# Four weight loads of the output projection moved out of a ring into buffers of a finished stage

### What does this kernel compute?

```python
def _hybrid_mixer(h, w_in, ..., w_branch_ssd, w_branch_gdn, w_out):
    proj = h @ w_in
    z, xbc, dt_raw, qkv, gate, a_raw, b_raw, merge_logits = jnp.split(proj, IN_SPLITS, axis=-1)
    ...
    y = _ssd_chunked(xs, dt, A, bs, cs) + ssd_D[:, None] * xs      # 32 heads in 4 groups
    y_ssd = _group_rmsnorm(y * jax.nn.silu(z), ssd_norm_w)
    ...
    o = _gated_delta_chunked(q, k, v, g, beta)                     # GDN: 16 heads of 128
    y_gdn = _rmsnorm(o, gdn_norm_w) * jax.nn.silu(gate)
    m = jax.nn.sigmoid(gate_ssd) * (y_ssd @ w_branch_ssd) + jax.nn.sigmoid(gate_gdn) * (y_gdn @ w_branch_gdn)
    return m @ w_out

def _peer(h, w_query, sub_keys, expert_down, expert_up):
    q = (h @ w_query).reshape(b, l, PEER_HEADS, 2, PEER_D_KEY)
    # scores against sub_keys, two top-16 choices, 16 of 16384 experts for each of 8 heads
    act = jax.nn.gelu(jnp.einsum("btd,bthkd->bthk", hb, expert_down[ib])) * gb
    return jnp.einsum("bthk,bthkd->btd", act, expert_up[ib])

h = h + _hybrid_mixer(rmsnorm(h), ...)
h = h + _peer(rmsnorm(h), ...)
out = rmsnorm(h)[:, N_META:]
```

### What was edited?

Halves `O_AT // 2 + 2` to `+ 5`, four of the output projection, no longer pass through the ring. They are loaded into four arena buffers, two above the SSD work space and two over the GDN heads' raw inputs, just before the ring's load of half `S_STARTS[0] // 2 + 17`, after a wait for `og_done`. `STREAM` is the ring's order without them, and the slot numbers, the waits of the reader and the slots of the up rows follow it. The semaphore `fin_in` is dropped and its loads counted on `const_in`.

```diff
+EXTRA = [O_AT // 2 + 2 + n for n in range(4)]
+STREAM = [half for half in range(N_HALVES) if half not in EXTRA]
+EXTRA_BEFORE = S_STARTS[0] // 2 + RING + 1
-UP_AT = N_HALVES % RING
+UP_AT = len(STREAM) % RING
...
+        extra = [take(2 * QW) for _ in range(2)]
+        extra += [take(2 * QW, at=raw_at + 2 * QW * n) for n in range(2)]
+        def weights_of(half):
+            return extra[EXTRA.index(half)] if half in EXTRA else ring[:, STREAM.index(half) % RING, :]
...
-            for half in range(N_QUARTERS // 2):
-                if half >= RING:
-                    for q in (2 * (half - RING), 2 * (half - RING) + 1):
+            for at, half in enumerate(STREAM):
+                if half == EXTRA_BEFORE:
+                    sp.wait_ge(K["og_done"], GDN_HEADS)
+                    for n, ahead in enumerate(EXTRA):
+                        sp.dma_start(extra[n], w_d[ahead]).then_inc(K["extra_in"], 16)
+                if at >= RING:
+                    for q in (2 * STREAM[at - RING], 2 * STREAM[at - RING] + 1):
                         sp.wait_ge(K["quarter_done"], q + 1)
-                sp.dma_start(ring[:, half % RING, :], w_d[half]).then_inc(W_IN[half % RING], 16)
+                sp.dma_start(ring[:, at % RING, :], w_d[half]).then_inc(W_IN[at % RING], 16)
...
+            def weights_in(half):
+                if half in EXTRA:
+                    pe.wait_ge(K["extra_in"], 16 * len(EXTRA))
+                else:
+                    at = STREAM.index(half)
+                    pe.wait_ge(W_IN[at % RING], 16 * (at // RING + 1))
...
-                pe.wait_ge(W_IN[half % RING], 16 * (half // RING + 1))
+                weights_in(half)
...
-                    last = mm(out[...], tokens, ring[:, half % RING, at:at + cols],
+                    last = mm(out[...], tokens, weights_of(half)[:, at:at + cols],
```

More of the change, by code:

```diff
@@ L184 @@
 N_HALVES = N_QUARTERS // 2
-UP_AT = N_HALVES % RING
+EXTRA = [O_AT // 2 + 2 + n for n in range(4)]
+STREAM = [half for half in range(N_HALVES) if half not in EXTRA]
+EXTRA_BEFORE = S_STARTS[0] // 2 + RING + 1
+UP_AT = len(STREAM) % RING
 PAIRS = OWN // HALVES_H
-assert UP_AT + 2 * U_RING <= RING
+assert UP_AT % 2 == 0 and 2 * U_RING <= RING and EXTRA_BEFORE < EXTRA[0] and EXTRA[-1] < N_HALVES - RING
 CONST = {}
@@ L307, in build @@
         early_sums = take(4 * P)
+        extra = [take(2 * QW) for _ in range(2)]
+        assert top[0] <= group_at
+        extra += [take(2 * QW, at=raw_at + 2 * QW * n) for n in range(2)]
+        assert top[0] <= head_at
+        def weights_of(half):
+            return extra[EXTRA.index(half)] if half in EXTRA else ring[:, STREAM.index(half) % RING, :]
+        top[0] = group_at
         assert top[0] <= group_at
@@ L338, in build @@
         assert top[0] <= raw_at + 256
-        up_rows = ring[:, UP_AT:UP_AT + 2 * U_RING, :].rearrange("p (s a) n -> p s (a n)", a=2)
+        up_rows = [ring[:, (UP_AT + 2 * u) % RING:(UP_AT + 2 * u) % RING + 2, :].rearrange("p a n -> p (a n)")
+                   for u in range(U_RING)]
         hf_hl = rounded("hf_hl", D_MODEL, at=head_at)
@@ L357, in build @@
             s_tap c_tap s_silu s_xt s_cb s_xc s_near_done s_w s_y s_yd
-            y_part y_ss y_std
+            y_part y_ss y_std extra_in
             m_part h_in h2_done f_part hf_ps hf_hi hf_lo sc_ps
@@ L362, in build @@
             expert_done h_spread act_done weight_done up_w_done up_used
-            fin_in out_done out_in""".split()
+            out_done out_in""".split()
         K = {n: sem(n) for n in names}
@@ L428, in _ @@
                 sp.dma_start(w_fin[b * OWN:(b + 1) * OWN, :], w_fin_d[0:1, b * 512:(b + 1) * 512].partition_broadcast(OWN)) \
-                    .then_inc(K["fin_in"], 16)
+                    .then_inc(K["const_in"], 16)
             sp.wait_ge(K["out_done"], 1)
@@ L465, in wide_k @@
                         pe.wait_ge(K["normed"], part + 1)
-                    pe.wait_ge(W_IN[half % RING], 16 * (half // RING + 1))
+                    weights_in(half)
                 kk, at = part * QT + k, (q % 2) * QW + k * P
-                last = columns(out[:, 0:L], ring[:, half % RING, at:at + P], n_all[:, kk, :], start=(kk == 0),
+                last = columns(out[:, 0:L], weights_of(half)[:, at:at + P], n_all[:, kk, :], start=(kk == 0),
                                stop=(kk == KT - 1))
@@ L498, in narrow @@
                     at = (q % 2) * QW + j * cols
-                    last = mm(out[j * width:(j + 1) * width, to:to + cols], tokens, ring[:, half % RING, at:at + cols],
+                    last = mm(out[j * width:(j + 1) * width, to:to + cols], tokens, weights_of(half)[:, at:at + cols],
                               start=start, stop=(part == KT - 1 or (u, part) == EARLY_QUARTERS[-1][-1]),
@@ L827, in up @@
                     last = mm(ps_low[b * OWN:(b + 1) * OWN, 0:512], up_w[:, t % A_RING, :],
-                              up_rows[:, t % U_RING, b * 512:(b + 1) * 512], start=False, stop=(t == OWN - 1),
+                              up_rows[t % U_RING][:, b * 512:(b + 1) * 512], start=False, stop=(t == OWN - 1),
                               skip_group_check=True)
@@ L1673, in _ @@
             dve.wait_ge(K["norm_rec"], 2)
-            dve.wait_ge(K["fin_in"], 64)
+            dve.wait_ge(K["const_in"], 80)
             V.scalar_tensor_tensor(out=out_sb, in0=ps_low[:, 0:512], scalar=norm_f[:, 2:3], in1=w_fin, op0=ALU.mult,
@@ L1757, in _ @@
                         pool.wait_ge(K["quarter_done"], 2 * (N_HALVES - RING + 2 * u + 2))
-                    rows_of(up_d, up_rows[:, u % U_RING, :], u).then_inc(UP_IN[u % U_RING], 16)
+                    rows_of(up_d, up_rows[u % U_RING], u).then_inc(UP_IN[u % U_RING], 16)
 def layout(x, meta_tokens, norm_mix_w, w_in, ssd_conv_w, ssd_conv_b, ssd_dt_bias, ssd_A_log, ssd_D,
```

### What did one profiled run look like?

One profiled execution on the slowest core, in us unless ns is written; L12 is line 12 of the kernel. 1 busy time (PEld: TensorE's weight loads), 2 busy tenths in 40 slices (PEclk: granted clock), 3 DMA queues, 4 the chain that ended last, 5 costly groups with the idle time before them and its releaser, 6 DMA issues.

```text
span 1077.8 us, 28351 instructions; the slowest of 8 cores (1071.0 to 1077.8 us)
## 1 busy us (share of the span) xinstructions
PE 925.3 (86%) x12365; PEld 617.7 (57%) x12365; DVE 466.5 (43%) x1209; ACT 280.2 (26%) x668; POOL 160.5 (15%) x234
## 2 busy tenths in 40 slices
PE   1889999999999999999999999998677658665665
PEld 0557777777777777777766576768435432222221
DVE  5255554555545545455442343323101455434333
ACT  5333333343333333333310311303101001000001
POOL 0031112222201122222010000000000034332310
PEclk9989999999999999999999999999656665555555
DMA  9977767977799776997776459797999989999997
GB/s 281 343 151 223 233 201 222 308 231 220 223 276 287 217 206 209 323 256 236 252 246 214 123 183 324 242 303 256 340 327 339 325 270 340 343 340 330 342 341 249
DMA packets 69659, 287.55 MB, mean 267 GB/s; under 512 B 7968, under 2 KB 8032, under 8 KB 61216
## 3 DMA queue, kind: packets, MB, share of 16 engines
q1 hardware_dynamic: 58896, 214.46, 61.5%
q0 software_dynamic: 10464, 71.05, 21.6%
q10 hardware_dynamic: 176, 0.23, 0.1%
HBM read 285.34 MB, written 0.36 MB: 265 GB/s over the span
## 4 chain that ended last, share of the span: by engine, by line
PE 65%; DMA 26%; DVE 4%; issue 2%; ACT 2%; SPq 0%; POOL 0%; POOLq 0%; DVEq 0%; ACTq 0%
PE ps_low L445 20%; PE ps_high L445 20%; DMA ring<-up,arena 15%; DMA ring<-w_stream 10%; PE ps_low L499 10%; PE ps_high L452 4%; PE ps_low L452 1%; DMA arena<-const 1%; PE ps_low L827 1%; PE ps_low L527 1%; PE ps_low L601 1%; DVE arena L1369 1%; PE ps_low L608 1%; PE ps_low L639 1%; PE ps_high L820 1%
## 5 line engine op out<-in xcount | busy, mean ns | idle before, releaser
L445 PE MATMUL ps_high<-arena,ring 128*64 128x272 f32 x1728 | 233.1, 398 | 5.3 <-DVE arena L1159 5.3
L499 PE MATMUL ps_low<-ring,arena 128*32 128x128 f32 (+1 forms) x4032 | 189.1, 313 | 34.9 <-DMA ring<-w_stream 30.9
L445 PE MATMUL ps_low<-arena,ring 128*64 128x272 f32 x1664 | 213.0, 400 | 0.0
L499 PEld LDWEIGHTS ps_low<-ring,arena 128*32 128x32 f32 (+1 forms) x4032 | 131.5, 122 | 77.1 <-DMA ring<-w_stream 36.4
L445 PEld LDWEIGHTS ps_high<-arena,ring 128*64 128x64 f32 x1728 | 127.0, 138 | 50.2 <-DVE arena L1159 6.1
L445 PEld LDWEIGHTS ps_low<-arena,ring 128*64 128x64 f32 x1664 | 121.3, 139 | 54.1 <-issue 6.4
L1665 DVE SCALAR_TENSOR_TENSOR arena<-arena,ps_high 128x2048 f32<-128x2048 f32 x32 | 73.2, 2288 | 102.2 <-PE ps_high L820 102.2
L827 PE MATMUL ps_low<-ring,arena 128*32 128x512 f32 x256 | 61.9, 1058 | 55.7 <-DMA ring<-up,arena 45.3
L1207 DVE SCALAR_TENSOR_TENSOR arena<-arena 128x272 f32<-128x272 f32 (+1 forms) x216 | 92.0, 453 | 3.8
L1743 POOL DMA_INDIRECT arena<-down,arena x32 | 30.1, 941 | 403.2 <-DVE arena L1626 317.2
L820 PEld LDWEIGHTS ps_high<-hf_hl,token_of 64*128 64x128 f32 x128 | 37.0, 318 | 64.0 <-issue 38.3
(11 more groups left out here) (271 smaller groups left out, 1049.4 us busy)
## 6 DMA issues: line engine op xcount, KB each, us to landing
ring<-w_stream SPq DMA_DIRECT2D x402, 512.0 KB, 8.6
arena<-gcs_scratch POOLq DMA_DIRECT2D x16, 192.0 KB, 7.3
arena<-xT SPq DMA_DIRECT2D x4, 544.0 KB, 8.7
arena<-const SPq DMA_DIRECT2D x1, 1024.0 KB, 13.9
arena<-gcs_scratch POOLq DMA_DIRECT2D x1, 512.0 KB, 17.3
arena<-down,arena POOLq DMA_INDIRECT x32, 33.0
ring<-up,arena POOLq DMA_INDIRECT x32, 34.2
arena<-xT POOLq DMA_DIRECT2D x1, 256.0 KB, 10.5
```

Of the source, the lines that this page charges most:

```text
L445: last = mm(out[g, :], lhsT[:, g], rhs, start=start, stop=stop)
L499: last = mm(out[j * width:(j + 1) * width, to:to + cols], tokens, ring[:, half % RING, at:at + cols], start=start, stop=(part == KT - 1 or ...
```

### What were the times without the change?

| what | before |
|---|---|
| time, median of 3 runs | 1080.95 us |
| time of the profiled execution | 1079.62 us |
| span of its slowest core, core 4 | 1077.8 us |
| spans of the 8 cores | 1071.0 to 1077.8 us |
| mean granted TensorE clock | 0.860 to 0.866 |
| TensorE matmul busy | 925.3 us (86%) |
| VectorE busy | 466.5 us (43%) |
| moved by DMA | 287.55 MB, mean 267 GB/s |
| chain that ended last | PE 65%, DMA 26%, DVE 4% |

### What was expected?

The prediction took the DMA engines' delivery rate (342 GB/s) as the bound after 750 us. Moving 2.10 MB out of that stretch saves 6.1 us: 1080.95 - 6.1 = 1074.8, predicted 1075.0 us, between 1073.0 and 1078.0.

### Faster or slower?

New time over old: 0.9943, so faster.

The changed kernel is faster: the ratio of its time to the time before is 0.9943, 95% interval 0.9921 to 0.9966. Of 1081 us that is 6.2 us (3.7 to 8.5). It took 1073.56, 1075.39 and 1077.33 us, median 1075.39. The ratio is that of the means, 1075.4 us against 1081.6 us of five executions of the kernel before (1080.19 to 1082.76), two more than the median of 1080.95 us rests on; the two medians are 5.6 us apart. Executions in which some cores ran at a lower granted clock, up to 1197 us long here and found with the kernel before as well, are left out, and so are such cores in the experiments (mostly cores 2 and 3, at 0.84 and about 22 us longer), where only cores with a mean granted clock over 0.856 are counted in a mean span.

A forecast was written before the change was run, and what follows sets the result against it.

The forecast's parts named there:

- the delivery of the DMA engines: After 750 us, branch and output projections: DMA engines busy 1.00 at 342 GB/s set the time; TensorE works 5.94 of 9 us.
- The size, 6.1 us: Output projection: four halves of 512 KB, 2.10 MB, leave the full stretch; at 342 GB/s that saves 6.1 us.
- the time forecast, 1075.0 us: Whole kernel: 1080.95 - 6.1 = 1074.8 us, predicted as 1075.0 us, between 1073.0 and 1078.0.
- The new place is free: Start of SSD stages: queue 0.37 busy, four loads need about 6 us behind 16 full ring slots; TensorE should not notice.
- SyncE's wait for the last head's output: SSD stages: this wait or the four early loads starve the ring, TensorE stops, end at 1084 us; chance of slower 0.03.
- The saving survives to the end: After the output projection: query projection, routing and first gather move with the stream, so the gathers start that much earlier.
- The named risk: Between stream and gathers: the queue's hole grows if routing on VectorE can't follow, eating one or two microseconds.
- the 4 us read from one core: Queue's hole between stream and gathers: 0.55 busy in 9 us, about 4 us idle, expected to stay as it is.
- up to 2 us of gain: Expectation for the late-loads run: only the queue's idle part just before the full stretch is won, giving 1079 to 1081 us.
- The share of 0.74: Queue's busy share just before 747 us, read as room, with TensorE busy nearly all the time and SyncE waiting for slots.

### Why the prediction held

**The main cause.** The kernel became 6.2 us faster (ratio 0.9943, 0.9921 to 0.9966) because four weight halves, 2.10 MB, are no longer fetched while the DMA queue is full (on every core from its last SSD group's transposes on, 738 to 744 us) but near 600 us, where it had room. The stage from the last SSD group's transposes to the output projection's norm sums shrank from 77.7 to 72.2 us, the mean of eight cores. On a second chip, when the same four buffers and early loads served four halves of a branch projection used near 710 us, before the queue fills for good, the mean core span stayed at 1076.0 us against 1076.2 before. When the same four output halves were loaded at 749 us it stayed at 1076.1. With two output halves loaded early it was 1072.5, with four 1070.6.

**What bounds the kernel there.** The prediction took the delivery of the DMA engines for the limit, TensorE having slack. The runs bear this out: with the four output halves loaded late TensorE stood still for 5.1 us at one place, and the stage took as long as with the four branch halves loaded early (78.6 and 78.5 us). The Trainium skill, page "DMA: Bandwidth & Descriptors", section "Bandwidth", states about 358 GB/s as the HBM side's limit for one core when both cores that share it stream. The trace is roughly in line with that: on core 0 after the change the windows of 9 us between 747 and 864 us run at 287 to 347 GB/s. A single window can lie above: before the change core 1 had 369 GB/s from 738 to 747 us.

**The size, 6.1 us.** It was 2.10 MB at 342 GB/s. The stage gave 5.5 us in the first trace, and 6.3 us on the second chip against the two kernels there that removed no bytes from it (78.5 less 72.2). The rate was the weak term: 342 is one window, its neighbours from 756 to 819 us on the same core have 315 to 350, and the mean from 747 to 792 us is 328 to 332 on all eight cores before; at 330 GB/s the same bytes are 6.4 us. Cores of equal work also differ in this stage, from 70.0 to 73.4 us after the change, so one core's trace could not have told 5.5 from 6.3. That the time forecast, 1075.0 us, and the median measured, 1075.39, are 0.4 us apart is in part luck: the three executions spread over 3.8 us, and the mean span of the profiled execution fell by 4.3 us.

**The new place is free.** The prediction said that TensorE would not notice the four loads near 600 us. The SSD stages took 142.16 us before and 142.11 after, with a spread of 0.05 between cores. The queue was 0.82 busy instead of 0.34 in the window in which they ran (core 0). The reason given was that the ring is full there and SyncE waits for slots. The windows that the prediction named for this don't show SyncE; its waits on core 4 before the change, from 590 to 760 us (total, times, longest), do:

```profile
SPq L423 <- PE ps_high L445: 57.2, 16, 5.6
SPq L423 <- PE ps_low L445: 51.9, 15, 5.2
```

L445 is the matmul of the wide quarters, and 109 of these 170 us are waits for it. SyncE's wait for the last head's output, with the four loads ahead of the ring the way to a slower kernel that was named, cost nothing that this stage shows: core 0 issued the four loads at 598.6 to 600.2 us, and the SSD stages kept their length.

**The saving survives to the end.** Query projection, routing and gathers were expected to move as a block, because they hang on the same queue. From the norm sums to the first gather it was 46.2 us before and 46.6 after, the gathers 206.4 and 206.9. The named risk, that the hole of the queue between stream and gathers grows by one or two microseconds, did not come true to that size: on the eight cores the queue stands idle there for 2.8 us before, not the 4 us read from one core, for 3.3 us after, and for 2.7 us when the changed kernel ran on the second chip. Single cores differ more (core 0: 2.6 and 4.7 us). Half a microsecond in each of the two stages is within the spread of the cores and can't be told from nothing.

**Where an estimate missed.** For the four output halves loaded late up to 2 us of gain were allowed, on the ground that the queue was 0.74 busy from 738 to 747 us on core 4. They were issued from 749 us on and found it full, and nothing was won (1076.1 us). The share of 0.74, which the prediction too read as room just before 747 us, is the mean of two states (core 4 before the change, busy share of the queue second from the end):

```profile
738.00:741.00 3.00, 2.79 (x86) 2.52 (x75) 0.80 (x4) 2.97 (x4) 0.00 (x0) 1.00 0.26 85
741.00:744.00 3.00, 3.00 (x84) 2.79 (x86) 2.38 (x4) 2.36 (x9) 0.00 (x0) 1.00 1.00 354
744.00:747.00 3.00, 3.00 (x100) 2.76 (x96) 0.76 (x4) 0.27 (x1) 0.00 (x0) 1.00 0.97 281
```

The queue is full from 741 us on, the moment of this core's last transposes (741.6 us). An idle share close to a full stretch is only of use to a load that is issued inside it.

### What carries over to other kernels?

Where a stretch is bound by the bytes of a stream that runs in order through a ring, a fetch can be moved to an earlier stage with idle queue time, if there is a free buffer that lasts until its use. In this kernel the gain was about the bytes moved divided by the stretch's rate (5.5 to 6.3 us measured, 6.4 worked out at 330 GB/s), and it reached the end because everything behind hangs on the same queue. The bytes must be taken from the full stretch itself: taken from a stage after which the ring fills up again, they brought 0.2 us or nothing. To judge such a change of half a per cent, compare a stage between two marks on all cores rather than the slowest core's span, which can be another core each time (core 4 before, core 0 after).

### What did the runs show of the hardware that was not expected?

On a second chip two cores of one die had a lower clock than the two others of the same die. With the changed kernel core 2 had a granted clock of 0.81 where core 0 had 1.00; windows of core 2, then core 0 (the clock stands third from the end):

```profile
100.00:200.00 100.00, 99.84 (x1304) 72.75 (x1302) 46.02 (x127) 31.66 (x77) 19.39 (x33) 0.81 0.68 183
200.00:300.00 100.00, 98.96 (x1630) 72.56 (x1628) 52.39 (x156) 36.52 (x88) 17.35 (x30) 1.00 0.85 253
```

```profile
100.00:200.00 100.00, 99.30 (x1594) 73.50 (x1592) 51.50 (x151) 34.39 (x84) 22.72 (x38) 1.00 0.83 228
200.00:300.00 100.00, 99.26 (x1595) 73.28 (x1592) 52.17 (x151) 36.91 (x90) 18.94 (x34) 1.00 0.82 237
```

Core 2 got 1304 matmul records done in 100 us instead of 1594, and was back at full clock in the next 100 us. 0.81 lies between the two levels of 2.4 and 1.2 GHz and is no mixture of them: every window of 10 us from 80 to 200 us has it. The loss lay in that early part: core 2 came to the first transposes of the SSD groups at 621.9 us, core 0 at 598.3, and its later stages were as long as those of the other cores (142.1 and 72.9 us). The Trainium skill, page "TensorE: Matmul & The Clock Gate", section "Seeing it yourself", describes a peak-current limiter that takes the clock of a whole die to 13/16, or 81.2%. The level agrees; the reach does not: only cores 2 and 3 showed it here, while cores 0 and 1 of the same die stayed at 1.00 in that stretch, and all eight cores run the same work.
